# Expert outputs weighted as they leave PSUM and added to the residual rows by accumulating transfers, in a hybrid decoder layer

### Which function is being tuned?

```python
x = x + m                                   # mixers
x = x + hier_moe(rmsnorm(x, norm_ffn_g))    # experts
y = rmsnorm(x, final_norm_g)

def hier_moe(h):
    ...
    w_top = softmax(top_v) * g_prob[grp]    # two weights for each token
    eid = grp * 4 + top_i
    for e in experts:
        act = silu(h @ w_gate[e]) * (h @ w_up[e]) * gate[..., e]
        out = out + act @ w_down[e]
```

### What does the change do?

The two weights of a token (W18, zeroed where there is no token) go through the same product with one-hot matrices as the row numbers do, which makes that product 64 columns wide instead of 32 and adds four small products. The result, WS, has one weight for each row of each step, and the two copies out of PSUM multiply by it. At the end the plain loads and VectorE's multiply and add are gone: GpSimd issues ten transfers that read y2_rows and add to X2 in SBUF, first the five of choice 0 (four of 1 MB with 256 tokens each, one of 8 tokens), then the five of choice 1, each of which waits for the one of choice 0 on the same rows. The squares of a block wait for both.

```diff
-            sp.wait_ge(sem("gu_mm1"), NS * STEPS)
-            sp.wait_ge(sem("dn_mm1"), NS * STEPS)
-            for s in range(2):
-                sp.wait_ge(sem(f"yo_out{s}"), 16 * ((STEPS + 1 - s) // 2))
-            for n in range(NTT):
-                m = rows_of(n)
-                for c in range(2):
-                    sp.dma_start(YG[n][c][0:m, :], y2_rows[c * T + n * P:c * T + n * P + m, :]).then_inc(sem(f"yg_in{n}"), 16)
...
-                mm = pe.matmul(ps[0:NSLOTS, 6, 0:S], OS[:, a, :], OQ[:, a, :], start=a == 0, stop=a == V18 - 1)
+                mm = pe.matmul(ps[0:NSLOTS, 6, 0:2 * S], OS[:, a, :], OQ[:, a, :, :].rearrange("p a b -> p (a b)"), start=a == 0, stop=a == V18 - 1)
             mm.then_inc(sem("slot_mm"), 1)
             pe.wait_ge(sem("routed"), 5)
-            for j in range(NS):
-                pe.matmul(ps[S * j:S * (j + 1), 4, 0:STEPS], SLT[0:NSLOTS, :], ident[0:NSLOTS, STEPS * j:STEPS * (j + 1)],
-                          start=True, stop=True).then_inc(sem("slot_mm"), 1)
+            for w, b in enumerate((4, 7)):
+                for j in range(NS):
+                    pe.matmul(ps[S * j:S * (j + 1), b, 0:STEPS], SLT[0:NSLOTS, w, :], ident[0:NSLOTS, STEPS * j:STEPS * (j + 1)],
+                              start=True, stop=True).then_inc(sem("slot_mm"), 1)
...
-                A(YO[i % 2][:, 0:HALF], ps[:, 5, :], ACT.Copy).then_inc(sem("yo_ev0"), 1)
+                A(YO[i % 2][:, 0:HALF], ps[:, 5, :], ACT.Copy, scale=WS[:, i:i + 1]).then_inc(sem("yo_ev0"), 1)
...
-                act.wait_ge(sem("comb"), n + 1)
+                act.wait_ge(sem(f"yg_in{n // 2}"), 32)
...
+            link(tt(W18.rearrange("p (c n) -> p c n", c=2), W18.rearrange("p (c n) -> p c n", c=2), mid(cc("valid"), 2), MUL))
...
-            link(tt(OQ, last(ROW, S), mid(cc("count", 0, S), V18), EQ))
-            link(tt(OQ, OQ, last(cc("tokv"), S), MUL))
+            link(tt(OQ[:, :, 1, :], last(ROW, S), mid(cc("count", 0, S), V18), EQ))
+            link(tt(OQ[:, :, 0, :], OQ[:, :, 1, :], last(cc("tokv"), S), MUL))
+            tt(OQ[:, :, 1, :], OQ[:, :, 1, :], last(W18, S), MUL)
...
-            nc.vector.tensor_copy(SLT[0:NSLOTS, :], ps[0:NSLOTS, 6, 0:S]).then_inc(sem("routed"), 1)
-
-            dve.wait_ge(sem("slot_mm"), 3 + NS)
+            nc.vector.tensor_copy(SLT[0:NSLOTS, :, :].rearrange("p a b -> p (a b)"), ps[0:NSLOTS, 6, 0:2 * S]).then_inc(sem("routed"), 1)
...
+            nc.vector.tensor_copy(WS, ps[:, 7, 0:STEPS]).then_inc(sem("routed"), 1)
+            dve.wait_ge(sem("routed"), 8)
...
-                nc.vector.tensor_copy(YO[i % 2][:, HALF:D], ps[:, 6, :]).then_inc(sem("yo_ev1"), 1)
-
-            for n in range(NTT):
-                m = rows_of(n)
-                for c in range(2):
-                    dve.wait_ge(sem(f"yg_in{n}"), 32)
-                    r_ = X2[0:m, n, :]
-                    ins_ = stt(r_, YG[n][c][0:m, :], q1[5 + c][0:m, n:n + 1], r_, MUL, ADD)
-                    if c == 0:
-                        link(ins_)
-                    else:
-                        ins_.then_inc(sem("comb"), 1)
-                if n:
-                    norm_row(n - 1, NTT, 1, YB[(n - 1) % 3], "y_ready", [(f"y_out{(n - 1) % 3}", 16 * ((n - 1) // 3))] if n >= 4 else [])
+                ts(YO[i % 2][:, HALF:D], ps[:, 6, :], WS[:, i:i + 1], None, MUL).then_inc(sem("yo_ev1"), 1)
+
+            for n in range(NTT - 1):
+                norm_row(n, NTT, 1, YB[n % 3], "y_ready", [(f"y_out{n % 3}", 16 * (n // 3))] if n >= 3 else [])
...
+            for s in range(2):
+                pool.wait_ge(sem(f"yo_out{s}"), 16 * ((STEPS + 1 - s) // 2))
+            for c in range(2):
+                for g in range(5):
+                    if c:
+                        pool.wait_ge(sem(f"yg_in{g}"), 16)
+                    if g < 4:
+                        a = c * T + 2 * g * P
+                        dst, src = X2[:, 2 * g:2 * g + 2, :], y2_rows[a:a + 2 * P, :].rearrange("(n p) d -> p n d", p=P)
+                    else:
+                        a = c * T + TP
+                        dst, src = X2[0:NSMP, NTT - 1, :], y2_rows[a:a + NSMP, :]
+                    pool.dma_start(dst, src, accum_op=ALU.add).then_inc(sem(f"yg_in{g}"), 16)
```

More of the change, by code:

```diff
@@ L311, in build @@
         _o += 2 * NE * NTT
-        LATER, ECOL, SLT = carve(_o, NE), carve(_o + NE, 1), carve(_o + NE + 1, S)
-        _o += NE + 1 + S
+        LATER, ECOL, SLT = carve(_o, NE), carve(_o + NE, 1), carve(_o + NE + 1, 2, S)
+        _o += NE + 1 + 2 * S
         EID, CHG = carve(_o, NSLOTS), carve(_o + NSLOTS, NSLOTS)
         _o += 2 * NSLOTS
-        GS, DS = (carve(2 * D + STEPS * j, STEPS) for j in range(2))
+        GS, DS, WS = (carve(2 * D + STEPS * j, STEPS) for j in range(3))
         OS = carve(_o, V18, NSLOTS)
-        OQ = carve(_o + V18 * NSLOTS, V18, S)
+        OQ = carve(_o + V18 * NSLOTS, V18, 2, S)
+        W18 = carve(RO + 540 + NTT * 5, V18)
         IDX_T, IDX_Y = idx[:, 0:STEPS], idx[:, STEPS:2 * STEPS]
@@ L1148, in _ @@
             gated(0)
+            act.wait_ge(sem("routed"), 8)
             for i in range(STEPS):
@@ L1616, in _ @@
             link(stt(ROW, SLOT, -float(S), POS, MUL, ADD))
-            link(tt(OQ, last(ROW, S), mid(cc("count", 0, S), V18), EQ))
-            link(tt(OQ, OQ, last(cc("tokv"), S), MUL))
+            link(tt(OQ[:, :, 1, :], last(ROW, S), mid(cc("count", 0, S), V18), EQ))
+            link(tt(OQ[:, :, 0, :], OQ[:, :, 1, :], last(cc("tokv"), S), MUL))
+            tt(OQ[:, :, 1, :], OQ[:, :, 1, :], last(W18, S), MUL)
             tt(OS, last(SLOT, NSLOTS), mid(cc("count", 0, NSLOTS), V18), EQ).then_inc(sem("routed"), 1)
             dve.wait_ge(sem("slot_mm"), 3)
-            nc.vector.tensor_copy(SLT[0:NSLOTS, :], ps[0:NSLOTS, 6, 0:S]).then_inc(sem("routed"), 1)
-            dve.wait_ge(sem("slot_mm"), 3 + NS)
+            nc.vector.tensor_copy(SLT[0:NSLOTS, :, :].rearrange("p a b -> p (a b)"), ps[0:NSLOTS, 6, 0:2 * S]).then_inc(sem("routed"), 1)
+            dve.wait_ge(sem("slot_mm"), 3 + 2 * NS)
             VS = ps[:, 4, 0:STEPS]
```

### What did one profiled run look like?

One profiled execution on the slowest core, in us unless ns is written; L12 is line 12 of the kernel. 1 busy time (PEld: TensorE's weight loads), 2 busy tenths in 40 slices (PEclk: granted clock), 3 DMA queues, 4 the chain that ended last, 5 costly groups with the idle time before them and its releaser, 6 DMA issues.

```text
span 1768.6 us, 21208 instructions
## 1 busy us (share of the span) xinstructions
PE 1585.7 (90%) x7922; PEld 997.6 (56%) x7922; DVE 673.8 (38%) x1259; ACT 367.1 (21%) x648; POOL 189.4 (11%) x296
## 2 busy tenths in 40 slices
PE   8999799997799999999999999999999588978950
PEld 5666466564577777777777765666445432322310
DVE  5040079545434345343353432577112401101108
ACT  3110231130232313313133135100012111101102
POOL 3008100030101011010110000000000011101100
PEclk9999899998899999999999999999999689989985
DMA  6111101154111111111111121455201378666636
GB/s 191 36 36 36 28 25 36 36 92 47 59 35 48 45 47 46 39 42 44 48 45 43 38 98 44 153 229 208 81 24 60 119 285 340 241 242 226 218 128 264
DMA packets 38614, 181.38 MB, mean 103 GB/s; under 512 B 5448, under 2 KB 5864, under 8 KB 29440
## 3 DMA queue, kind: packets, MB, share of 16 engines
q1 hardware_dynamic: 22384, 114.03, 18.7%
q0 software_dynamic: 16144, 66.10, 11.4%
HBM read 336.93 MB, written 38.21 MB: 212 GB/s over the span
## 4 chain that ended last, share of the span: by engine, by line
PE 83%; DMA 7%; DVE 5%; issue 2%; ACT 2%; SPq 0%; POOL 0%; DVEq 0%; ACTq 0%; POOLq 0%
PE ps L457 35%; PE ps L810 7%; PE ps L867 7%; PE ps L779 6%; PE ps L881 3%; DMA arena<-in_w_gu 3%; PE ps L724 3%; PE ps L638 2%; PE ps L633 2%; DMA scr<-h_rows,idx 2%; PE ps L616 2%; PE ps L643 2%; PE ps L472 1%; PE ps L798 1%; DVE arena L1657 1%
## 5 line engine op out<-in xcount | busy, mean ns | idle before, releaser
L457 PE MATMUL ps<-arena,wring 128*128 128x344 f32 x2208 | 669.2, 453 | 0.0
L457 PEld LDWEIGHTS ps<-arena,wring 128*128 128x128 f32 x2208 | 406.5, 190 | 192.9 <-issue 5.2
L867 PE MATMUL ps<-arena,scr 128*32 128x512 f32 x1280 | 151.4, 625 | 22.9 <-DMA arena<-in_w_gu 22.9
L1739 POOL DMA_DIRECT2D gate_scratch<-stage x96 | 52.0, 542 | 759.1 <-ACT stage L1020 524.3
L810 PE MATMUL ps<-arena 128*128 128x512 f32 (+1 forms) x288 | 125.6, 594 | 1.2 <-DVE arena L1511 1.2
L779 PE MATMUL ps<-arena,wring 128*128 128x344 f32 x384 | 111.2, 451 | 0.0
L867 PEld LDWEIGHTS ps<-arena,scr 128*32 128x32 f32 x1280 | 41.4, 114 | 118.4 <-issue 98.0
L779 PEld LDWEIGHTS ps<-arena,wring 128*128 128x128 f32 x384 | 72.5, 189 | 38.6
L810 PEld LDWEIGHTS ps<-arena 128*128 128x128 f32 (+1 forms) x288 | 50.7, 178 | 71.0 <-issue 69.2
L881 PE MATMUL ps<-arena,scr 128*32 128x512 f32 x640 | 77.1, 625 | 13.3 <-issue 11.9
L1637 DVE TENSOR_TENSOR scr<-scr,ps 128x256 f32<-128x256 f32 x20 | 8.4, 422 | 190.0 <-ACT scr L1137 190.0
(11 more groups left out here) (397 smaller groups left out, 1848.8 us busy)
## 6 DMA issues: line engine op xcount, KB each, us to landing
arena<-in_w_gu SPq DMA_DIRECT2D x160, 1024.0 KB
arena<-in_w_dn SPq DMA_DIRECT2D x80, 1024.0 KB
wring<-in_w_all SPq DMA_DIRECT2D x61, 512.0 KB, 3.7
gate_scratch<-stage POOLq DMA_DIRECT2D x96, 172.0 KB, 2.2
arena<-gate_scratch POOLq DMA_DIRECT2D x4, 2064.0 KB, 8.5
scr<-gate_scratch POOLq DMA_DIRECT2D x4, 2064.0 KB, 9.0
arena<-y_rows SPq DMA_DIRECT2D x16, 512.0 KB, 9.5
arena<-in_w_out SPq DMA_DIRECT2D x2, 2048.0 KB, 11.2
```

What stands on the lines that cost most here:

```text
L457: mm = pe.matmul(ps[:, c, 0:CW], wring[:, slot, k, :], H[:, k, chunk(c)], start=k == 0, stop=k == KT - 1)
L867: mm = pe.matmul(ps[S * j:S * (j + 1), i % 2, :], XT[i % 2][:, k * P + S * j:k * P + S * (j + 1)], GU[j][:, k * 2 * HID:(k + 1) * 2 * HID] ...
L1739: pool.dma_start(gate_scratch[:, bass.ds(base + g, 1), chunk(c)], stage[:, c:c + 1, :]).then_inc(sem(f"gate_out{c}"), 16)
```

### How long did it take before?

| | |
|---|---|
| Time, median of 3 runs | 1785.58 us (1779.35 to 1785.87) |
| Profiled execution: its own time, its span | 1770.31 us, 1768.6 us |
| PE busy | 1585.7 us (90%) |
| DVE busy | 673.8 us (38%) |
| ACT busy, POOL busy | 367.1 us (21%), 189.4 us (11%) |
| Chain that ended last | PE 83%, DMA 7%, DVE 5%, issue 2%, ACT 2% |
| 16 loads of y2_rows of 512 KB, issue to landing | 9.5 us (median) |

### Did it help?

Slower: a run takes 0.83% more time than it did.

| | before | with the change |
|---|---|---|
| Time, median of 15 runs | 1775.93 us (1770.79 to 1785.87) | 1792.14 us (1783.37 to 1799.54) |
| Ratio to before, 95% interval | | 1.0083 (1.0062 to 1.0104) |
| Profiled execution: its time, its span | 1770.31 us, 1768.6 us | 1788.82 us, 1787.2 us |
| DVE busy, whole span | 673.8 us | 653.8 us |
| From the landing of the last scatter to the end | 48.4 us | 58.9 us |

The kernel became slower by 0.83% (0.62 to 1.04%), which is 14.7 us of 1776. The first three runs of before, on which the forecast stood, had a median of 1785.58 us; fifteen have 1775.93.

The account below looks back on a forecast made before the run. The prediction took accumulating transfers at half the plain rate to bound the end in VectorE's place. Some 10 us there plus 2.5 us of routing made about 12 us slower: 1796 us, range 1778 to 1820.

Parts of the forecast that it names:

- VectorE stops being the bound of the end: After the last scatter: nine times 2.60 us, 23 us, leave VectorE, and the end becomes bound by transfers.
- The rival that the forecast named: End of the kernel: accumulating transfers run at the plain rate, last lands near 1751, end at 1760, time about 1779 us.
- both branches: End of the kernel: accumulating at half the plain rate, ending about 1778 us, or at the plain rate, ending at 1760.
- The rate of the accumulating transfers: Reading back y2_rows: half the plain rate, 204 GB/s, since the destination is read too; 41 us for 8.45 MB.
- The end: After the last scatter: transfers to about 1770 us with stores, then about 8 us of block work: 1778, some 10 later.
- The routing: One-hot product of 5.02 us widens, one more multiply of 0.77 us, five small operations and waits: plus 2.5 us.
- The weighted copies: Copies out of PSUM in the twenty steps: cost what plain ones do, steps stay as they are.
- The sum: Whole kernel: end some 10 us later plus routing 2.5 us, about 12 us slower; 1796 us predicted.
- main term: End of the kernel: accumulating transfers at half the plain rate make it end some 10 us later.

### Why was the prediction right, and in which terms it was not?

**What made the kernel slower.** In the same time accumulating transfers move half the bytes that plain ones do, and at the end there is little else for the chip to do meanwhile. In the trace of the change the ten transfers that read the experts' rows back ran at 208 GB/s with all DMA engines busy; the plain loads before ran at 408. With nothing but the accumulation taken away (each transfer overwrites the rows instead of adding to them), the same ten transfers ran at 401 GB/s, the stretch from the landing of the last scatter to the end fell from 58.9 to 39.0 us, and the kernel took 1771.2 us, less than before (ratio 0.9965, 0.9940 to 0.9990). With the plain loads and VectorE's adds put back and all else of the change kept, the stretch was 47.7 us and the kernel took 1779.2 us, the same as before (ratio 1.0011, 0.9990 to 1.0031). With only one of a token's two expert rows accumulated it lay between, at 48.1 us and a ratio of 1.0023.

**VectorE stops being the bound of the end.** The forecast took 23 us of multiplying and adding off VectorE. It happened: busy time there fell from 36.0 to 13.8 us. As forecast, it bought nothing, since the transfers became the bound: the DMA engines' busy time in the stretch (share times length) rose from 32 us (0.66 of 48.6) before to 54 us (0.92 of 58.9) with the change. Without the accumulation the stretch was 39.0 us, 9.4 less than before, and the accumulation added 19.9. The rival that the forecast named, transfers that add at the plain rate, had the end about 40 us after the last scatter and the kernel some 6 us faster. The kernel whose transfers do not add behaved like that (39.0 us, 0.35% or 6 us faster), so the forecast had both branches about right and it was the rate that chose between them.

**The rate of the accumulating transfers.** No row of before had it; the forecast took half the plain rate, because the destination must be read as well, and got 204 GB/s for a measured 208. This was an assumption: its size was borne out, its reason was not tested. The Trainium skill (Collectives: The Full Stack, "The bandwidth ceiling: the fold count and why AG ≠ RS ≠ AR") puts a reduce-scatter among cores at half the rate of an all-gather, because each add needs two source reads, and holds this for rings of three or more ranks. No collective runs here, but the trace shows the same ratio: 208 against 401 to 408 GB/s. Whether it is the second read or the adding that takes the time, no run here tells apart.

**The end.** The forecast had the last accumulating transfer land about 50 us after the last scatter, pushed back by the stores of finished blocks, with 8 us to follow, 10 us more in all. Measured: 48.7 us and 9.0 us (with a buffer for each block, where the landing can be read as a wait), and 10.5 us more in all (9.8 against a second trace of the kernel before). That the first of each token's two rows is added for all tokens before any second one plays no part in it: with the two interleaved the first squares started 11.6 us earlier and the stretch stayed at 58.8 us. With three buffers some scalings wait for stores; nine buffers took 1.2 us off the stretch, where two traces of one kernel differ by 0.7.

**The routing, mis-sized.** The forecast gave 2.5 us for a product of twice the width, a further multiply and some small steps. It was 0.9 us (24.2 to 25.1 us): the further multiply took 0.76 us as forecast, but the 36 products of 64 columns took 5.07 us against 5.02 with 32, so the width cost 0.05 us.

**The weighted copies, mis-sized.** The forecast had them cost what the plain ones do, and the twenty steps stay as they are. ScalarE's copy went from 597 to 688 ns and VectorE's from 691 to 751 ns, 1.8 and 1.2 us over twenty steps, on engines that mostly wait there. The first gather to the last scatter took 303.6 and 303.5 us in two traces of the kernel before and 305.8 to 316.1 us in six of kernels with weighted copies. TensorE was busy 252.0 and 253.0 us of these steps in the two, at a mean granted clock of 0.92, and 254.3 to 262.8 us in the six for the same 2120 products, with 262.8 us at a clock of 0.89 in the longest. So a part of these differences goes with slower matmuls and not with the copies; whether the weighted copies bring that about, no run here tells. By the timed runs the loss is small: all of the change except the accumulating end costs 2 us, with an interval from 2 us less to 5.5 us more. The steps may have lost a few microseconds, and the cause of that stays open.

**The sum.** The forecast added 12 us to a base of 1785.58 us, which gives 1797.6; it put down 1796, a little under its own sum. Measured were 1792.1 us, and 14.7 us more (0.83%) on a base that fifteen runs put at 1775.93. Direction and main term were right: slower by over 0.5% had been given 0.52. That the time came within 4 us of the forecast is in part luck, because a base taken 10 us too high made up for a difference taken 3 us too small. On the base of fifteen runs the same 12 us would have given 1788. Of the 14.7 us, 10.5 are the end and 0.9 the routing by the traces; the remaining 3 fit the steps and the width of the interval (11 to 18 us).

### What carries over to other kernels?

An add that moves from an engine into a transfer is paid for in the time of the DMA engines: here an accumulated byte cost about as much of it as two plain ones. Add up the engines' time of the stretch before and after (here 32 and 54 us against a stretch of 48) and compare with what bounded it. Here they were already two thirds busy and little else remained to be done, so the move lost. By the same count it should pay where the DMA engines have idle time to give; no run here tried that. In this stretch, bound by the engines' total time, another order of the transfers changed nothing and more buffers 1.2 us.

### What did the runs show of the hardware that was not expected?

- A copy out of PSUM with a factor from SBUF for each row is dearer than a plain one: on ScalarE 688 ns instead of 597 for 512 columns, on VectorE 751 instead of 691. Groups of instructions in the kernel before and with the change (line, engine, operation, count, busy us, mean ns, idle before):

```profile
L1650 DVE COPY scr<-ps 128x512 f32<-128x512 f32 x20 | 13.8, 691 | 71.0 <-PE ps L881 71.0
...
L1144 ACT ACTIVATE scr<-ps 128x512 f32<-128x512 f32 x20 | 11.9, 597 | 46.1 <-PE ps L881 46.1
```

```profile
L1649 DVE TENSOR_SCALAR scr<-ps,scr 128x512 f32<-128x512 f32 x20 | 15.0, 751 | 74.0 <-PE ps L875 74.0
L1138 ACT ACTIVATE scr<-ps,scr 128x512 f32<-128x512 f32 x20 | 13.8, 688 | 49.6 <-PE ps L875 49.6
```

  The Trainium skill (ScalarE: Activation LUTs, "What ACT_TABLE_LOAD costs") puts each `[128,1]` operand that is given by pointer, as the factor is here, at about 93 ns. The trace agrees: 91 ns more on ScalarE.
- 36 float32 products with 80 columns of weights took 5.02 us with 32 moving columns and 5.07 us with 64, at a granted clock of 0.50 and 0.51 (the level of 1.2 GHz) just after TensorE had waited for the routing on VectorE. At these sizes the further 32 columns cost next to nothing.
- The twenty expert steps take from 303.5 to 316.1 us in eight traces (of the kernel before, the change and its variants), and the mixers before them end within a range of 6.4 us (1389.2 to 1395.6 us), in kernels that are the same up to there. A difference of two spans below 1% says little before it is cut into stretches.
